# Post-norm residual of a hybrid decoder layer: multiply by the gain ahead of the rstd, pool chunks first in w_out, a shorter planner look-ahead

## The chip, the cores and the metric

The kernel runs on all 8 cores of one Trainium2 chip. Every core runs the same program on its own data: one prompt of 2048 tokens and 16 decode sequences of 8 tokens. Nothing is exchanged between cores. The metric is the device time in microseconds of the slowest core.

## The reference, cut to what matters

```python
# one layer; d_model 1024, d_ff 2816; prompt (8, 2048, 1024), sample (128, 8, 1024)
def _rms(x, g):
    y = x * rsqrt(mean(x * x, axis=-1) + 1e-6)
    return y * g

def _layer(x, c, ...):
    sh1, sc1, ga1, sh2, sc2, ga2 = split(silu(c) @ w_ada + b_ada)
    h = _rms(x, g_pre1) * (1 + sc1) + sh1
    u = h @ w_in                          # 1536 wide: xb 512, gb 512, pb 512
    xc = causal_dwconv(xb, w_conv, b_conv)             # 4 taps
    hr = rglru(xc, ...)                   # two block gates, then h = a*h + b over time
    lru_out = hr * gelu(gb)
    pz = multiscale_pool(pb) @ w_pool * pool_scale     # windows 2, 4, 8, 16
    m = concat([lru_out, pz]) @ w_out
    x = x + ga1 * _rms(m, g_post1)
    h2 = _rms(x, g_pre2) * (1 + sc2) + sh2
    up = causal_dwconv(h2 @ w_up, w_fconv, b_fconv)    # 3 taps, 5632 wide
    f = (gelu(up[:2816]) * up[2816:]) @ w_down
    x = x + ga2 * _rms(f, g_post2)
```

The same layer runs on the prompt (zero states) and on the sample (states given); the new states are outputs too.

## The kernel before

**Tiles.** The prompt is cut into 8 tiles of 256 tokens (two row halves of 128, `nsub` = 2), and the sample of 128 rows is the ninth tile. `tile(t, sample, phase)` has two parts. M is the mixer: load of x into `xres`, pre-norm and transposes to `hT`, w_in, convolution, gates, LRU scan, pooling, the eight chunks of `mixT` (0 to 3 from the LRU, 4 to 7 from the pool), w_out (L858), the first residual, and the second norm with its transposes into `h2T`. F is the FFN: 11 pairs of up-projection (L917, banks 0 and 1), convolution and gelu, and down-projection (L972, banks 4 to 7, left open over all pairs), then the second residual and the store of y. M uses banks 2 and 3 for all its matmuls; w_out writes both for the first row half, and again for the second.

**Order in the program.** M(0), then M(t+1) and F(t) for t = 0 to 6, the G1 vectors of the sample (`mk_G`), M(8), F(7), the G2 vectors, F(8). There are two `xres` buffers, so the load of x for M(t+2) waits for the store of y of F(t). `G_tm` holds the post-norm gain times the gate, row by row.

**Weights.** w_ada and, for F(0), w_up and w_down are read in float32 by software DMA (POOL queue) and cast; F(0) also stores them in bf16 in DRAM (`wscr`), from which F(1) to F(8) read them on the SP queue. There are three slots for w_up and four for w_down.

**The planner.** `S.op` and `S.dma` only record nodes, with the names (`R(...)`) that each reads and writes. Readers wait for the last writer of a name, writers for its readers and its last writer; a TensorE write behind a TensorE write of one name is only kept in order. `schedule` (L195 to L266) then simulates the engines with estimated durations, 1.5 us for every hand-on between engines and, for the Exp of `rstd_from`, 10 us more (`RSTD_LAT`). At each step it takes, over all engines, the ready node of the earliest start (in steps of 0.4 us), and of those the lowest in program order; on each engine it looks at no more than `LOOK` of the lowest ready nodes. The result is a fixed order for each engine, with semaphore waits; on the chip each engine works through its list in order.

**The residual** (`residual_update`, L636 to L649), for each row half: Square of the 1024 columns in PSUM with their sum (ACT, L642; its product goes to `tbuf` and is not used), Ln and Exp of that one column (`rstd_from`, L598 and L599), then on DVE `tbuf = ps * rstd * G` (L645) and `xr = tbuf + xr` (L648). M uses `xn[i]` as `tbuf`, F the one buffer `tmp_tm`. ACT loads a table when it goes from Gelu or Tanh to Exp or Ln and back.

## Time and profile before

| | |
|---|---|
| time, median of 2 runs | 1194.37 us (1192.54 to 1196.21) |
| the profiled execution | 1199.64 us, its slowest core's span 1198.1 us |
| granted TensorE clock, mean over the span | 0.845 (cores of the other die 0.862) |
| TensorE matmul busy | 828.4 us, 69% |
| VectorE busy | 700.1 us, 58% |
| ScalarE busy | 732.1 us, 61% |
| GpSimd busy | 158.0 us, 13% |
| DMA engines | nine tenths or more busy in every slice up to 300 us, about half after |

All is read on core 2, the slowest of the profiled execution. Times on the timeline are microseconds from the start of the span. A line is a line of the kernel printed above. PE is the matmul side of TensorE, ACT is ScalarE, DVE is VectorE. The arrow in a row names what ended the idle time before it.

### The profile page before, as it was taken

What the parts mean: (1) busy time and instruction counts of PE and PEld (TensorE: products, weight loads), DVE (VectorE), ACT (ScalarE), POOL (GpSimd) and SP (SyncE); (2) the same over time, 40 slices, a digit from 0 to 9 for tenths busy, and PEclk for the clock granted to TensorE, in tenths of its full rate; (3) what the DMA queues carried; (4) which work ended last, traced back from release to release, by engine and by line L of the source; (5) the groups of instructions that cost most, each with busy time, mean ns of one, the idle gap of its engine ahead of it and who ended that gap; (6) DMA issues with size and microseconds to landing.
All of it is one profiled execution on the core that took longest, in us unless ns stands there. A gap on an engine that the chain in (4) does not pass through costs nothing.

```text
span 1198.1 us, 22632 instructions; the slowest of 8 cores (1180.3 to 1198.1 us)
## 1 busy us (share of the span) xinstructions
PE 828.4 (69%) x6868; PEld 671.0 (56%) x6868; DVE 700.1 (58%) x1618; ACT 732.1 (61%) x1508; POOL 158.0 (13%) x389
## 2 busy tenths in 40 slices
PE   0044565665769876976997599589759975993374
PEld 0033354554548755864885488468537853892163
DVE  1012334454346775786687478757846774887574
ACT  1025354364356966795888479678957785676164
POOL 2001312121000110120011002101100120110031
PEclk9996687876668988997998799889979987997597
DMA  9999999999745635554564366446535642673085
GB/s 202 162 162 160 172 197 171 201 204 194 230 151 174 239 106 172 191 191 162 188 220 160 125 212 231 141 148 226 191 122 179 212 164 82 225 258 117 18 275 197
DMA packets 74967, 213.61 MB, mean 178 GB/s; under 512 B 4576, under 2 KB 39904, under 8 KB 61920
## 3 DMA queue, kind: packets, MB, share of 16 engines
q1 hardware_dynamic: 34128, 176.64, 44.5%
q0 software_dynamic: 40720, 35.52, 22.4%
q8 instruction: 57, 0.93, 0.3%
q14 instruction: 62, 0.51, 0.2%
HBM read 220.03 MB, written 27.64 MB: 207 GB/s over the span
## 4 chain that ended last, share of the span: by engine, by line
PE 42%; DMA 21%; ACT 13%; issue 11%; DVE 11%; POOL 0%; DVEq 0%; ACTq 0%; POOLq 0%; SPq 0%
PE ps L917 18%; DMA sb_wu<-w_ada 10%; PE ps L972 9%; DMA sb_wu<-w_up 9%; PE ps L858 5%; PE ps L618 4%; PE ps L711 4%; DVE sb_accT L949 2%; DVE sb_accG L949 2%; DVE sb_xn L645 1%; PE ps L757 1%; ACT sb_accT L943 1%; DVE sb_hr L843 1%; DMA sb_wu<-wscr 1%; ACT sb_xn L642 1%
## 5 line engine op out<-in xcount | busy, mean ns | idle before, releaser
L917 PE MATMUL ps<-sb_h2T,sb_wu 128*128 128x256 bf16 (+1 forms) x3168 | 396.7, 281 | 65.9 <-DMA sb_wu<-w_up 45.5
L917 PEld LDWEIGHTS ps<-sb_h2T,sb_wu 128*128 128x128 bf16 x3168 | 307.8, 103 | 122.5 <-issue 78.3
L972 PE MATMUL ps<-sb_wd,sb_fT 128*128 128x256 bf16 x1496 | 204.9, 291 | 49.4 <-DVE sb_fT L955 45.6
L949 DVE SCALAR_TENSOR_TENSOR sb_accT<-sb_extA,sb_vecs,sb_accT 128x256 f32<-128x256 f32 (+1 forms) x396 | 182.4, 466 | 43.3 <-ACT sb_accT L943 41.4
L949 DVE SCALAR_TENSOR_TENSOR sb_accG<-sb_extA,sb_vecs,sb_accG 128x256 f32<-128x256 f32 (+1 forms) x396 | 182.2, 467 | 35.4 <-ACT sb_accG L943 30.5
L972 PEld LDWEIGHTS ps<-sb_wd,sb_fT 128*128 128x128 bf16 x1496 | 153.1, 104 | 81.6 <-issue 56.1
L928 ACT COPY sb_extA<-ps 128x512 f32<-128x512 f32 x176 | 101.7, 583 | 73.3 <-PE ps L917 65.3
L618 PE MATMUL ps<-sb_ident,sb_xn 128*128 128x128 f32 x272 | 66.0, 365 | 87.1 <-DVE sb_xn L610 80.6
L858 PE MATMUL ps<-sb_w_out_sb,sb_mixT 128*128 128x256 bf16 x544 | 87.4, 322 | 46.7 <-DVE sb_mixT L850 31.0
L943 ACT ACTIVATE sb_accT<-sb_extA,sb_vecs 128x256 f32<-128x256 f32 (+1 forms) x198 | 113.6, 585 | 6.8 <-DVE sb_accT L949 3.1
L946 DVE TENSOR_SCALAR sb_accG<-sb_extA,sb_vecs 128x256 f32<-128x256 f32 (+1 forms) x99 | 39.9, 404 | 116.0 <-ACT sb_extA L928 77.9
L618 PEld LDWEIGHTS ps<-sb_ident,sb_xn 128*128 128x128 f32 x272 | 39.4, 181 | 107.5 <-issue 106.3
L858 PEld LDWEIGHTS ps<-sb_w_out_sb,sb_mixT 128*128 128x128 bf16 x544 | 60.7, 114 | 68.1 <-issue 52.8
L895 POOL COPY sb_state<-sb_extA 128x8 f32<-128x8 f32 x88 | 29.6, 336 | 472.6 <-ACT sb_extA L928 466.0
L955 DVE TENSOR_TENSOR sb_fT<-sb_accG,sb_accT 128x512 bf16<-128x512 f32 (+1 forms) x99 | 65.1, 659 | 31.0 <-ACT sb_accG L954 28.1
L711 PE MATMUL ps<-sb_hT,sb_w_in_sb 128*128 128x256 bf16 (+1 forms) x576 | 75.2, 287 | 3.1 <-ACT sb_gg L725 2.8
L511 PE MATMUL ps<-sb_silu_sb,sb_wu 128*128 128x17 bf16 x384 | 12.0, 175 | 92.0 <-DMA sb_wu<-w_ada 92.0
L622 ACT ACTIVATE sb_hT<-ps,sb_mod_fm,sb_scA 128x256 bf16<-128x256 f32 x64 | 33.4, 560 | 66.1 <-DVE sb_scA L530 43.7
L711 PEld LDWEIGHTS ps<-sb_hT,sb_w_in_sb 128*128 128x128 bf16 x576 | 57.9, 105 | 14.0 <-issue 4.1
L511 PEld LDWEIGHTS ps<-sb_silu_sb,sb_wu 128*128 128x128 bf16 x384 | 11.2, 102 | 95.1 <-issue 95.1
L943 ACT ACTIVATE sb_accG<-sb_extA,sb_vecs 128x256 f32<-128x256 f32 (+1 forms) x99 | 58.1, 587 | 8.8 <-DVE sb_accG L949 8.7
L954 ACT ACTIVATE sb_accG<-sb_accG 128x512 f32<-128x512 f32 (+1 forms) x99 | 58.8, 603 | 5.7 <-DVE sb_accG L949 5.2
(107 smaller groups left out, 1023.9 us busy)
## 6 DMA issues: line engine op xcount, KB each, us to landing
sb_wu<-wscr SPq DMA_DIRECT2D x88, 1024.0 KB, 5.7
sb_wd<-wscr SPq DMA_DIRECT2D x88, 512.0 KB, 4.8
sb_wu<-w_ada POOLq DMA_DIRECT2D x12, 1024.0 KB, 31.1
sb_wu<-w_up POOLq DMA_DIRECT2D x22, 512.0 KB, 26.0
wscr<-sb_wu SPq DMA_DIRECT2D x11, 1024.0 KB, 11.4
sb_xres<-xp SPq DMA_DIRECT2D x16, 512.0 KB, 3.5
yp<-sb_xres SPq DMA_DIRECT2D x16, 512.0 KB, 2.6
sb_wd<-w_down POOLq DMA_DIRECT2D x11, 512.0 KB, 25.9
```

The source lines that it names most:

```text
L618: S.op("pe", lambda e, c=c, i=i, bank=bank, off=off: e.transpose(out=ps[:, bank, off + i * 128: off + (i + 1) * 128], in_=xn[i][:, c * 128 ...
L622: S.op("act", lambda e, c=c, bank=bank, off=off: e.activation(out=dstT[:, c, 0:N], in_=ps[:, bank, off:off + N], func=AF.Identity, scale=s ...
L711: S.op("pe", lambda e, k=k, bank=bank, part=part, col0=col0: e.matmul(ps[:, bank, part * 256: part * 256 + N], lhsT=w_in_sb[:, k, col0:col ...
L858: S.op("pe", lambda e, i=i, k=k, half=half, lo=lo, qq=qq: e.matmul(ps[:, lo + half, qq * 256:(qq + 1) * 256], lhsT=mixT[:, k, i * 128:(i + ...
L917: S.op("pe", lambda e, h=h, jj=jj, k=k, b=banks[h], wu=wu: e.matmul(ps[:, b, jj * 256: jj * 256 + N], lhsT=wu[:, k, h, jj * 128:(jj + 1) * ...
L928: S.op("act", lambda e, ext=ext, b=b: e.copy(out=ext[:, :, 2:2 + TS], in_=ps[:, b, :].rearrange("p (j c) -> p j c", j=2)), reads=[r_ps[b]] ...
L943: S.op("act", lambda e, a3=a3, x3=x3, h=h, j=j: e.activation(out=a3, in_=x3[:, :, 2:2 + TS], func=AF.Identity, scale=v_ffn(h, j, 2), bias= ...
L946: S.op("dve", lambda e, a3=a3, x3=x3, h=h, j=j: e.tensor_scalar(out=a3, in0=x3[:, :, 2:2 + TS], scalar1=v_ffn(h, j, 2), scalar2=v_ffn(h, j ...
L949: S.op("dve", lambda e, a3=a3, x3=x3, h=h, j=j, k=k: e.scalar_tensor_tensor(out=a3, in0=x3[:, :, k:k + TS], scalar=v_ffn(h, j, k), in1=a3, ...
L954: S.op("act", lambda e, ei=ei: e.activation(out=accG[ei][:, :, 0:N], in_=accG[ei][:, :, 0:N], func=AF.Gelu_apprx_tanh), reads=[r_accG[ei]] ...
L955: S.op("dve", lambda e, ei=ei, fi=fi: e.tensor_tensor(out=fT[fi][:, :, 0:N], in0=accG[ei][:, :, 0:N], in1=accT[ei][:, :, 0:N], op=ALU.mult ...
L972: S.op("pe", lambda e, jj=jj, i=i, half=half, j=j, qq=qq: e.matmul(ps[:, 4 + 2 * i + half, qq * 256:(qq + 1) * 256], lhsT=fT[fi][:, jj, i ...
```

## The change

The planner's `LOOK` goes from 128 to 48. In w_out the eight chunks are taken in the order 4, 5, 6, 7, 0, 1, 2, 3. In the residual, Square writes its unused product to a buffer of its own (in M the first half of `hT`, in F the first half of the tile's `h2T`); DVE multiplies PSUM by `G` without the rstd; and one `scalar_tensor_tensor` then makes `xr = tbuf * rstd + xr`. Square and the multiply both write a new name, `r_pslock`, one for the whole kernel, which holds no data: it puts all Squares and multiplies of residuals in program order.

```diff
--- before.py
+++ after.py
@@ -209,7 +209,7 @@
         T = {e: 0.0 for e in ENGS}
         order = {e: [] for e in ENGS}
         done = 0
-        LOOK = 128
+        LOOK = 48
         cur_tset = [None]
         dma_pipe = [0.0]
         TL = 1.4
@@ -430,6 +430,7 @@
         r_exth = [[R("exth%d_%d" % (i, h)) for h in range(2)] for i in range(NE)]
         r_extb = [[R("extb%d_%d" % (i, h)) for h in range(2)] for i in range(NE)]
         r_hs = R("hs")
+        r_pslock = R("pslock")
         fT = [sb("fT%d" % i, [128, 2, 256], BF16) for i in range(NF)]; r_fT = [R("fT%d" % i) for i in range(NF)]
         ps = st.enter_context(nc.psum_tensor("ps", [128, 8, 512], F32)); r_ps = [R("ps%d" % b) for b in range(8)]
         r_wscr_u = [R("wscru%d" % s) for s in range(NPAIR)]
@@ -633,20 +634,21 @@
                     S.op("dve", lambda e, bi_b=bi_b, t3=t3, d3=d3: e.tensor_tensor(out=d3, in0=t3, in1=bi_b, op=ALU.add),
                          reads=[r_tmpS, r_bias], writes=[r_dstT[c]])
 
-        def residual_update(src_ps_lo, xr, r_xr, i, which, st_base, tbuf, r_tbuf):
+        def residual_update(src_ps_lo, xr, r_xr, i, which, st_base, tbuf, r_tbuf, jbuf, r_jbufs):
             lo = src_ps_lo
             src = ps[:, lo:lo + 2, :]
             ssq = stats[:, st_base + i:st_base + i + 1]
             rs = stats[:, st_base + 2 + i:st_base + 3 + i]
             r_ss, r_rs = r_stats[st_base // 4], r_stats[st_base // 4 + 1]
-            S.op("act", lambda e: e.activation(out=tbuf[:].rearrange("p (a b) -> p a b", a=2), in_=src, func=AF.Square, accum_out=ssq),
-                 reads=[r_ps[lo], r_ps[lo + 1]], writes=[r_tbuf, r_ss])
+            t2 = tbuf[:].rearrange("p (a b) -> p a b", a=2) if len(tbuf.shape) == 2 else tbuf
+            S.op("act", lambda e: e.activation(out=jbuf, in_=src, func=AF.Square, accum_out=ssq),
+                 reads=[r_ps[lo], r_ps[lo + 1]], writes=r_jbufs + [r_ss, r_pslock])
+            S.op("dve", lambda e: e.tensor_tensor(out=t2, in0=src, in1=G_tm[:, which, :].rearrange("p (a b) -> p a b", a=2), op=ALU.mult),
+                 reads=[r_ps[lo], r_ps[lo + 1], r_G[which]], writes=r_tbuf + [r_pslock])
             rstd_from(ssq, rs, r_ss, r_rs)
-            S.op("dve", lambda e: e.scalar_tensor_tensor(out=tbuf[:].rearrange("p (a b) -> p a b", a=2), in0=src, scalar=rs,
-                                                         in1=G_tm[:, which, :].rearrange("p (a b) -> p a b", a=2), op0=ALU.mult, op1=ALU.mult),
-                 reads=[r_ps[lo], r_ps[lo + 1], r_rs, r_G[which]], writes=[r_tbuf])
-            S.op("dve", lambda e: e.tensor_tensor(out=xr[:, i, :], in0=tbuf[:], in1=xr[:, i, :], op=ALU.add),
-                 reads=[r_tbuf, r_xr[i]], writes=[r_xr[i]])
+            S.op("dve", lambda e: e.scalar_tensor_tensor(out=xr[:, i, :].rearrange("p (a b) -> p a b", a=2), in0=t2, scalar=rs,
+                                                         in1=xr[:, i, :].rearrange("p (a b) -> p a b", a=2), op0=ALU.mult, op1=ALU.add),
+                 reads=r_tbuf + [r_rs, r_xr[i]], writes=[r_xr[i]])
 
         lru_i = [0]
         pair_n = [0]
@@ -853,14 +855,15 @@
                 for i in range(nsub):
                     lo = 2
                     for half in range(2):
-                        for k in range(8):
+                        for kk, k in enumerate((4, 5, 6, 7, 0, 1, 2, 3)):
                             for qq in range(2):
-                                S.op("pe", lambda e, i=i, k=k, half=half, lo=lo, qq=qq: e.matmul(
+                                S.op("pe", lambda e, i=i, k=k, kk=kk, half=half, lo=lo, qq=qq: e.matmul(
                                     ps[:, lo + half, qq * 256:(qq + 1) * 256], lhsT=mixT[:, k, i * 128:(i + 1) * 128],
                                     rhs=w_out_sb[:, k, half * 512 + qq * 256: half * 512 + (qq + 1) * 256],
-                                    start=(k == 0 and qq == 0), stop=(k == 7 and qq == 1)),
+                                    start=(kk == 0 and qq == 0), stop=(kk == 7 and qq == 1)),
                                      reads=[r_mixT[k], r_wout], writes=[r_ps[lo + half]])
-                    residual_update(lo, xr, r_xr, i, 0, 8, xn[i], r_xn[i])
+                    residual_update(lo, xr, r_xr, i, 0, 8, xn[i], [r_xn[i]],
+                                    hT[:, 0:4, :].rearrange("p (x y) b -> p x (y b)", x=2), [r_hT[c] for c in range(4)])
                 norm_transpose(xr, r_xr, nsub, N, sample, scB, r_scB, 24, r_mod[3], h2T[t % 2], r_h2T[t % 2], 16, use_m=True)
 
             if phase == "F":
@@ -959,7 +962,8 @@
                     emit_down(*pend.pop(0))
 
                 for i in range(nsub):
-                    residual_update(4 + 2 * i, xr, r_xr, i, 1, 24, tmp_tm, r_tmp)
+                    residual_update(4 + 2 * i, xr, r_xr, i, 1, 24, tmp_tm, [r_tmp],
+                                    h2T[t % 2][:, 0:4, :].rearrange("p (x y) b -> p x (y b)", x=2), [r_h2T[t % 2][c] for c in range(4)])
                     dsty = ys if sample else yp[t * TP + i * 128: t * TP + (i + 1) * 128, :]
                     S.dma("sp", lambda e, i=i, dsty=dsty: e.dma_start(out=dsty, in_=xr[:, i, :]), reads=[r_xr[i]], sem_res=r_xr[i], nbytes=524288)
 
```

## Rows read from the trace of the kernel before

**Rows 1.** The page: TensorE's busy time, and the chain that ended last, by line.

```profile
PE 828.4 (69%) x6868; PEld 671.0 (56%) x6868; DVE 700.1 (58%) x1618; ACT 732.1 (61%) x1508; POOL 158.0 (13%) x389
...
PE ps L917 18%; DMA sb_wu<-w_ada 10%; PE ps L972 9%; DMA sb_wu<-w_up 9%; PE ps L858 5%; PE ps L618 4%; PE ps L711 4%; DVE sb_accT L949 2%; DVE sb_accG L949 2%; DVE sb_xn L645 1%; PE ps L757 1%; ACT sb_accT L943 1%; DVE sb_hr L843 1%; DMA sb_wu<-wscr 1%; ACT sb_xn L642 1%
```

**Rows 2.** Windows: length, busy PE, PEld, DVE, ACT, POOL, clock, DMA, GB/s.

```profile
650.00:678.00 28.00, 15.45 (x92) 11.15 (x91) 13.34 (x15) 12.20 (x29) 0.00 (x0) 0.68 0.31 100
...
900.00:980.00 80.00, 69.18 (x613) 59.41 (x612) 60.32 (x141) 66.59 (x133) 11.60 (x33) 0.97 0.59 198
```

**Rows 3.** Timeline (start, length, engine, line), M(4) to F(4), the path.

```profile
649.83 4.42 PE L858 MATMUL ps<-sb_w_out_sb,sb_mixT 128*128 128x256 bf16 x20 [4.19 <-DVE sb_mixT L850]
...
654.35 1.02 ACT L642 ACTIVATE sb_xn<-ps 128x1024 f32<-128x1024 f32 x1 [2.88 <-PE ps L858]
...
655.54 1.28 ACT L598 ACT_TABLE_LOAD   x1
...
656.83 0.20 ACT L598 ACTIVATE sb_stats<-sb_stats 128x1 f32<-128x1 f32 x1
...
657.60 1.02 ACT L642 ACTIVATE sb_tmp_tm<-ps 128x1024 f32<-128x1024 f32 x1 [0.56 <-PE ps L972]
...
660.41 5.32 PE L858 MATMUL ps<-sb_w_out_sb,sb_mixT 128*128 128x256 bf16 x32 [2.47 <-DVE sb_xn L645]
...
665.82 1.02 ACT L642 ACTIVATE sb_xn<-ps 128x1024 f32<-128x1024 f32 x1 [2.99 <-PE ps L858]
...
672.02 1.22 DVE L648 TENSOR_TENSOR sb_xres<-sb_tmp_tm,sb_xres 128x1024 f32<-128x1024 f32 x1
...
678.05 0.63 PE L917 MATMUL ps<-sb_h2T,sb_wu 128*128 128x256 bf16 x2
```

**Rows 4.** Timeline, M(6) to F(6).

```profile
867.36 3.43 PE L858 MATMUL ps<-sb_w_out_sb,sb_mixT 128*128 128x256 bf16 x20
...
870.88 1.02 ACT L642 ACTIVATE sb_xn<-ps 128x1024 f32<-128x1024 f32 x1 [3.00 <-PE ps L858]
...
877.79 3.57 PE L972 MATMUL ps<-sb_wd,sb_fT 128*128 128x256 bf16 x16 [4.71 <-DVE sb_fT L955]
...
881.15 4.67 PE L858 MATMUL ps<-sb_w_out_sb,sb_mixT 128*128 128x256 bf16 x32
```

**Rows 5.** Timeline, M(2) to F(2).

```profile
436.53 0.47 ACT L815 ACTIVATE sb_mixT<-ps,sb_vecs 128x256 bf16<-128x256 f32 x1 [3.32 <-PE ps L813]
...
438.78 2.13 PE L858 MATMUL ps<-sb_w_out_sb,sb_mixT 128*128 128x256 bf16 x18
...
441.01 1.02 ACT L642 ACTIVATE sb_xn<-ps 128x1024 f32<-128x1024 f32 x1 [3.02 <-PE ps L858]
...
446.05 3.65 PE L858 MATMUL ps<-sb_w_out_sb,sb_mixT 128*128 128x256 bf16 x32 [0.42 <-DVE sb_xn L645]
...
449.80 1.02 ACT L642 ACTIVATE sb_xn<-ps 128x1024 f32<-128x1024 f32 x1 [1.32 <-PE ps L858]
...
453.06 1.23 DVE L648 TENSOR_TENSOR sb_xres<-sb_xn,sb_xres 128x1024 f32<-128x1024 f32 x1
```

**Rows 6.** Timeline, M(1) to F(1), beside the end of F(0).

```profile
304.60 1.02 ACT L642 ACTIVATE sb_xn<-ps 128x1024 f32<-128x1024 f32 x1 [3.08 <-PE ps L858]
...
309.11 5.92 PE L917 MATMUL ps<-sb_h2T,sb_wu 128*128 128x256 bf16 x32 [4.60 <-DMA sb_wu<-w_up]
...
319.46 1.28 DVE L645 SCALAR_TENSOR_TENSOR sb_xn<-ps,sb_stats,sb_G_tm 128x1024 f32<-128x1024 f32 x1
...
342.51 0.63 PE L917 MATMUL ps<-sb_h2T,sb_wu 128*128 128x256 bf16 x2
```

**Rows 7.** Timeline, M(8) with F(7)'s residual, and the end.

```profile
1098.60 1.28 DVE L645 SCALAR_TENSOR_TENSOR sb_tmp_tm<-ps,sb_stats,sb_G_tm 128x1024 f32<-128x1024 f32 x1
...
1118.37 4.17 PE L858 MATMUL ps<-sb_w_out_sb,sb_mixT 128*128 128x256 bf16 x20 [4.97 <-DVE sb_mixT L850]
...
1191.88 1.28 DVE L645 SCALAR_TENSOR_TENSOR sb_tmp_tm<-ps,sb_stats,sb_G_tm 128x1024 f32<-128x1024 f32 x1 [5.26 <-ACT sb_stats L599]
```

## The prediction

> **What bounds the kernel now.** I read the page of the slowest core first [rows 1]: no engine is busy over 70% of the span, so the time is made of stretches with different limits. The windows view splits them [rows 2]. In the middle of a prompt tile TensorE is busy 69.18 of 80 us, at a granted clock of 0.97; where one tile's FFN gives way to the next it is busy 15.45 of 28 us at 0.68 (most of it at the lower of its two levels), and VectorE and ScalarE are busy less than half. These handovers come eight times, after M(0) to M(7), and a shorter one after M(8). So I followed the timeline through one, from M(4) to F(4) (M is a tile's mixer part, F its FFN part) [rows 3]. It is one chain, and it is serial: TensorE gets the last mixT chunk of M(4) at 649.83; 20 matmuls of w_out; Square; table load; Ln and Exp of one column; the 1.28 us multiply (L645) that reads PSUM; only then, at 660.41, the 32 matmuls of the second row half, since both halves use banks 2 and 3; Square, Ln, Exp, multiply, add (L648); norm; transposes; the first L917 of F(4) at 678.05. That is 28.2 us, in which the rest of F(3) is done beside it.
>
> **LOOK 128 to 48.** The planner looks at the lowest 48 ready names of an engine. Matmuls into one bank are ordered one behind the other, so TensorE has at most one ready name per bank; counted over the planner's lists of the kernel before, no list ever holds more than 8 names. The cut does nothing: 0 us.
>
> **The order of k in w_out.** Before, k runs 0 to 7, and chunks 0 to 3 (LRU) are the late ones in M(4): the L858 row names L850, which writes them, as what it waited for. So 12 of 32 matmuls ran ahead and 20 stand behind chunk 3, 4.42 us [rows 3]. With 4 to 7 first, only k=3 is left, 4 matmuls, 0.9 us. 16 matmuls go from the path: 3.5 us here; in M(6), 20 in 3.43 us [rows 4], so 2.7. I take 3.0 for M(4) to M(7), whose LRU ends last. In M(2) and M(3) the pool chunk is last: 18 matmuls run in 2.13 us after L815 at 436.53 [rows 5]; with the new order 20 stand there. Nothing gained, and 0.2 lost.
>
> **Bank release.** Before, banks 2 and 3 come free after Square, Ln, Exp and the multiply by rstd. After, DVE multiplies by G alone and needs no rstd; it waits only for Square (both write r_pslock), and Ln and Exp run beside it. From Square's start: 1.19 until ACT is at its next instruction (654.35 to 655.54), 0.1 for the hand-on, the multiply, and 0.15 to PE. The multiply is a tensor_tensor from PSUM, which the trace does not show; nearest are L648 (tensor_tensor, SBUF, 1.23 [rows 5]) and L645 (PSUM, 1.28 [rows 6]). I take 1.28, sum 2.7 us. Before, from Square to the first matmul of the second half: 5.0 in M(2) [rows 5], 6.1 in M(4) [rows 3], 10.3 in M(6) [rows 4]. What goes beyond 5.0 is work of the old F that the planner put between: it has to be done somewhere, so I credit little of it. Bounds 2.3 and 7.6 per tile, taken 3.0.
> The rows put the table load at 655.54 for 1.28 us and Ln at 656.83, right behind it [rows 3]. The Trainium skill (ScalarE: Activation LUTs, What ACT_TABLE_LOAD costs) adds a drain of about 1380 ns to each switch, 2.66 us in all; by that page, as an estimate, 1.4 us more would be hidden in each handover with a switch, some 5 us in all. The trace does not show the drain, so the sum leaves it out.
>
> **The second half's residual.** After Square of i=1 stood multiply and add, 1.28 + 1.21; now the multiply runs beside Ln and Exp and one scalar_tensor_tensor is left. From Square to the end of the residual: in M(2), undisturbed, 449.80 to 454.29 (453.06 + 1.23), 4.5 us [rows 5]; new 1.3 + 1.28 + 0.07 + 1.28 = 3.9. In M(4) the chain from the second Square to F(4)'s first matmul is 12.2 [rows 3]; without F(3)'s two residual passes of DVE between, 2.5 of it would go. Bounds 0.6 and 2.5, taken 1.0. DVE's busy time does not change: two passes of 1024 before and after. The first half's add is off the path in both.
>
> **The new wait.** r_pslock is one name for all residuals, in program order. So the Squares and multiplies of F(t), which stand behind M(t+1)'s in the program, now wait for the second multiply of M(t+1). Before, F(3)'s first Square (657.60) ran ahead of M(4)'s second (665.82). Behind F's residual wait yp's DMA and the xres load of M(t+2). New, M(4)'s second multiply ends about 661 (649.83 + 0.9 + 0.1 + 2.7 + 4.7 for the second half + 2.6); F(3)'s Squares, multiplies and last passes follow, about 7 us, to 668, against 673.24 before (672.02 + 1.22) [rows 3]: no later. Behind the waiting Square on ACT is only what the planner puts there, and it plans this wait. The junk output of Square goes to hT or h2T, whose readers are done.
>
> **Handover M(0).** F(0) is fed by software DMA of w_up, in the chain with 9% of the span [rows 1]; an earlier start is given back. 0.
>
> **Handover M(1).** Square at 304.60, but the multiply only at 319.46, behind F(0) work that waited for weights (L917 at 309.11), and F(1) starts at 342.51 [rows 6]. In the planner's time an Exp costs 10 us more; so it placed the multiply far back in DVE's order, among F(0)'s. Now the multiply has no Exp ahead of it and the second half can run inside the DMA wait. If it gets there (done by 311), the chain can end at about 323: 19 us. If it still stands behind the pair that waits for DMA (its matmuls end at 315.0), it starts at 315 and not after the multiply at 320.7: 6 us. If the planner moves nothing, 1. Taken 10.
>
> **Handover M(8), the sample tile, and the end.** M(8) is limited by DVE: 64 short scans back to back, and F(7)'s two residuals (L645 and L648, 2.5 us each) stand among them, the first L645 at 1098.60 [rows 7]. The new wait moves these 5.0 us behind M(8)'s multiply. The k order takes 16 of 20 matmuls, 3.3 us; the last residual 0.7. Sum 9.0; but F(7)'s residual now shares DVE and ACT with the norm of M(8): 0 to 5 us back, taken 3. Net 6. At the very end the multiply of 1.28 us, which starts at 1191.88 [rows 7], hides under the table load ahead of Ln: 1.2 us.
>
> **Sum.** M(4) to M(7): 4 x (3.0 + 3.0 + 1.0) = 28. M(2), M(3): 2 x (3.0 + 1.0 - 0.2), less 0.8 each since the planner may turn which chunk is last: 6. M(1) 10, M(8) 6, end 1.2. Together 51 us. The profiled execution took 1199.64 us with a span of 1198.1, so it would be 1148.4; the median shown is 1194.37, 5.3 lower, which gives 1143.
>
> **The rivals.**
> *B, the handover is short but the tile is not.* F's leftover work (in M(6) 16 L972 run at 877.79, 10 us after w_out began [rows 4]) was done under the old chain; TensorE is busy 86% of the time outside the handovers [rows 2], so what is pushed out lengthens the tile. For it: the density. Against: in 28 us of handover PE has 12.5 us idle, DVE 14.7, ACT 15.8, more than the 7 I take. It keeps M(8), the end, half of M(1) and a quarter of the rest: 6 + 1.2 + 5 + 8.5 = 21; 1173.
> *C, the excess goes too.* The second half no longer waits behind F's leftovers, and the array does not fall to the lower level: the 32 matmuls took 5.32 us in M(4) at 0.68 granted and 3.65 in M(2) [rows 3, 5]. Then the release is worth the mean of the three shown, 7.1 - 2.7 = 4.4, in each of six handovers, the matmuls give 1 us more in four, and M(1) gives 19: 6 x 1.4 + 4 + 9 = 21 more, 1122. The Trainium skill (TensorE: Matmul & The Clock Gate, What's actually happening) says the array gets half of its pulses after being idle and all of them when busy; shorter idle would help by that page.
> *D, slower.* One mechanism: F(t)'s residual is late through r_pslock, and with it the xres load and M(t+2), whose LRU chain then ends after F(t+1) does, as M(8)'s does now: TensorE stands idle for it until 1118.37 [rows 7]. The 7 us taken per handover are lost once F's residual ends 7 us later than now (680 instead of 673 in M(4)); to be 2% slower it would have to end 12 us later, in each of seven tiles. My timing has it 5 us earlier, so this needs the planner to set M(t+1)'s second half far back. At that point the time is 1218 or more; a mild case gives 1200.
> *E, the k order turns against it.* If the pool chunk is last everywhere, 16 more matmuls of 0.11 stand behind it: 3.0 + 1.8 lost in four tiles against the sum, 1162. I count it within the forecast's own range.
>
> **Chances.** Forecast 0.60 (own range 1130 to 1163), B 0.18, C 0.15, D 0.07. Two per cent is 1170.5 and 1218, about what a measurement of this kernel can tell from no change. Faster by over 2%: 0.60 + 0.15 + a little of B = 0.77. Slower: most of D, 0.05. Within: 0.18. Range 1118 to 1177: it takes in B and C, and leaves out D and the tails.
>
> **What would show it.** In the timeline of the new kernel: right or wrong on k, 4 matmuls of w_out (not 20) between the last L850 and Square; on bank release, the second half's matmuls less than 3.5 us after Square's start, while Ln and Exp run; on the wait, F(t)'s Squares behind M(t+1)'s second multiply and the xres load no later; in M(8), no wide DVE pass among the scans; from w_out's last chunk to the first L917 some 21 us in place of 28 in M(4). The forecast is wrong if the handovers shrink but the stretches of 70 to 80 us between them grow (B), if the second half still starts over 5 us after Square (the planner's order), or if TensorE waits for the transposes of a late M (D).

## The result

| | |
|---|---|
| kernel before | 1199.76 us, median of 13 runs |
| changed kernel | 1188.52 us, median of 14 runs |
| ratio | 0.9889, 95% interval 0.9854 to 0.9924 |
| its profiled execution | 1179.1 us, span of the slowest core (core 1) 1177.5 us |

The medians are over all runs; the ratio is taken over those in which no die was in the slower state, so it is not the quotient of the two medians. The change is worth 1.1%, about 13 us by the ratio, where 51 were forecast. The page of the changed kernel shows the same picture as [rows 1], with TensorE's busy time 18 us lower:

```profile
PE 810.5 (69%) x6868; PEld 661.2 (56%) x6868; DVE 699.2 (59%) x1618; ACT 720.0 (61%) x1501; POOL 168.3 (14%) x389
...
PE ps L920 17%; DMA sb_wu<-w_ada 11%; PE ps L976 9%; DMA sb_wu<-w_up 8%; PE ps L860 5%; PE ps L713 4%; PE ps L619 3%; DVE sb_accT L952 2%; ACT sb_h2T L644 1%; DVE sb_xres L649 1%; DVE sb_accG L952 1%; DMA yp<-sb_xres 1%; ACT sb_accT L946 1%; DVE sb_xn L646 1%; DMA sb_xres<-xp 1%
```

Windows (same columns as [rows 2]): the handover from M(4) to F(4) and a stretch behind it.

```profile
646.00:669.00 23.00, 9.72 (x74) 7.28 (x71) 13.00 (x14) 13.15 (x29) 0.00 (x0) 0.79 0.44 137
890.00:970.00 80.00, 74.48 (x653) 63.37 (x652) 60.90 (x144) 66.62 (x135) 14.59 (x33) 0.99 0.62 207
```

So some handovers are what was forecast. The timeline from M(4) to F(4) on core 1, against [rows 3]:

```profile
647.05 0.60 PE L860 MATMUL ps<-sb_w_out_sb,sb_mixT 128*128 128x256 bf16 x4
647.74 1.02 ACT L644 ACTIVATE sb_hT<-ps 128x1024 bf16<-128x1024 f32 x1 [2.99 <-PE ps L860]
...
650.40 3.65 PE L860 MATMUL ps<-sb_w_out_sb,sb_mixT 128*128 128x256 bf16 x32 [2.75 <-DVE sb_xn L646]
...
663.64 1.28 DVE L649 SCALAR_TENSOR_TENSOR sb_xres<-sb_tmp_tm,sb_stats,sb_xres 128x1024 f32<-128x1024 f32 x1
...
668.56 0.64 PE L920 MATMUL ps<-sb_h2T,sb_wu 128*128 128x256 bf16 x2
```

Four matmuls stand behind the last chunk in place of 20, the second half starts 2.66 us after Square's start in place of 6.06, and the first L920 comes 21.5 us after the last chunk in place of 28.2. But others are not. The timeline from M(2) to F(2), against [rows 5]:

```profile
424.58 3.00 PE L860 MATMUL ps<-sb_w_out_sb,sb_mixT 128*128 128x256 bf16 x26
427.68 1.02 ACT L644 ACTIVATE sb_hT<-ps 128x1024 bf16<-128x1024 f32 x1 [3.55 <-PE ps L860]
428.97 1.22 DVE L646 TENSOR_TENSOR sb_xn<-ps,sb_G_tm 128x1024 f32<-128x1024 f32 x1 [3.46 <-ACT sb_hT L644]
429.33 1.28 ACT L599 ACT_TABLE_LOAD   x1
430.34 5.32 PE L860 MATMUL ps<-sb_w_out_sb,sb_mixT 128*128 128x256 bf16 x32 [2.75 <-DVE sb_xn L646]
430.63 0.20 ACT L599 ACTIVATE sb_stats<-sb_stats 128x1 f32<-128x1 f32 x1
...
435.75 1.02 ACT L644 ACTIVATE sb_hT<-ps 128x1024 bf16<-128x1024 f32 x1 [4.63 <-PE ps L860]
437.04 1.22 DVE L646 TENSOR_TENSOR sb_xn<-ps,sb_G_tm 128x1024 f32<-128x1024 f32 x1 [6.25 <-PE ps L976]
438.18 1.27 DVE L649 SCALAR_TENSOR_TENSOR sb_xres<-sb_xn,sb_stats,sb_xres 128x1024 f32<-128x1024 f32 x1
438.42 1.02 ACT L644 ACTIVATE sb_h2T<-ps 128x1024 bf16<-128x1024 f32 x1 [1.54 <-DVE sb_xn L646]
439.62 0.30 ACT L599 ACTIVATE sb_stats<-sb_stats 128x1 f32<-128x1 f32 x2
439.70 1.23 DVE L646 TENSOR_TENSOR sb_tmp_tm<-ps,sb_G_tm 128x1024 f32<-128x1024 f32 x1 [0.24 <-ACT sb_h2T L644]
...
441.22 1.28 DVE L649 SCALAR_TENSOR_TENSOR sb_xres<-sb_tmp_tm,sb_stats,sb_xres 128x1024 f32<-128x1024 f32 x1 [0.29 <-ACT sb_stats L600]
442.42 1.28 DVE L649 SCALAR_TENSOR_TENSOR sb_xres<-sb_xn,sb_stats,sb_xres 128x1024 f32<-128x1024 f32 x1
```

Read it from 430.63. The first half's rstd is ready at 431, but its last pass (L649) runs only at 438.18, behind the second half's multiply (437.04). The Ln of the second half comes at 439.62, 2.85 us after its Square (435.75 + 1.02), and then F(1)'s multiply and last pass stand ahead of M(2)'s. From Square to the end of M(2)'s residual: 435.75 to 443.70, 7.95 us, where the prediction had 3.9 and the kernel before 4.5 [rows 5].

**The ledger.** One core's timeline is one sample, so every kernel below is read in the same way: means over the eight cores of its profiled execution, in us. A handover runs from the last mixT chunk of M(t) to the first up matmul of F(t), a stretch from there to the last chunk of M(t+1). Where stretches are given as a sum over six, they are those ahead of the handovers of M(2) to M(7).

| handovers of M(2) to M(7), sums over six | before | after | forecast change | change |
|---|---|---|---|---|
| w_out behind the last chunk | 25.7 | 18.1 | about -10 | -7.6 |
| until the second half's first matmul | 43.4 | 18.3 | -18 | -25.1 |
| second half's matmuls | 25.8 | 27.2 | 0 | +1.4 |
| last matmul to last residual pass | 30.4 | 49.3 | -6 | **+18.9** |
| norm, to the first up matmul | 36.7 | 40.7 | 0 | +4.0 |
| sum | 162.0 | 153.6 | -34 | -8.4 |

The mean end of the cores went from 1189.1 to 1172.1, -17.0. That is one execution of each kernel, and a little more than the 13 us of the ratio. Of the 17.0, -10.2 is there by the last chunk of M(2) (428.5 to 418.3): F(1) starts 3.5 earlier and the stretch behind it is 6.6 shorter; M(1)'s handover itself is as long as before (41.8 and 42.0). From there to the last chunk of M(7) nothing is gained: the five handovers of M(2) to M(6) are 6.8 shorter, the five stretches behind them 6.6 longer, and a tile takes 109.24 in place of 109.29. The last -6.6 are M(7)'s handover (-1.6), the stretch to M(8)'s last chunk (-3.7), M(8)'s handover (-0.9) and the rest (-0.3).

### The profile page after: what moved, and what is told of

Its sections match the earlier page's. It is cut to its first block, busy times and chain, and to the rows that moved or that the text cites. A ratio compares the mean times of both kernels' runs of the same rounds, so it can differ in the third digit from the quotient of the medians.

```text
span 1177.5 us, 22641 instructions; the slowest of 8 cores (1164.7 to 1177.5 us)
## 1 busy us (share of the span) xinstructions
PE 810.5 (69%) x6868; PEld 661.2 (56%) x6868; DVE 699.2 (59%) x1618; ACT 720.0 (61%) x1501; POOL 168.3 (14%) x389
## 4 chain that ended last, share of the span: by engine, by line
PE 40%; DMA 22%; ACT 14%; DVE 12%; issue 11%; POOL 1%; DVEq 0%; ACTq 0%; SPq 0%; POOLq 0%
PE ps L920 17%; DMA sb_wu<-w_ada 11%; PE ps L976 9%; DMA sb_wu<-w_up 8%; PE ps L860 5%; PE ps L713 4%; PE ps L619 3%; DVE sb_accT L952 2%; ACT sb_h2T L644 1%; DVE sb_xres L649 1%; DVE sb_accG L952 1%; DMA yp<-sb_xres 1%; ACT sb_accT L946 1%; DVE sb_xn L646 1%; DMA sb_xres<-xp 1%
## 5 line engine op out<-in xcount | busy, mean ns | idle before, releaser
L920 PE MATMUL ps<-sb_h2T,sb_wu 128*128 128x256 bf16 (+1 forms) x3168 | 391.1, 279 | 69.6 <-DMA sb_wu<-w_up 47.4
L920 PEld LDWEIGHTS ps<-sb_h2T,sb_wu 128*128 128x128 bf16 x3168 | 307.3, 102 | 123.4 <-issue 82.2
L976 PE MATMUL ps<-sb_wd,sb_fT 128*128 128x256 bf16 x1496 | 199.6, 287 | 28.5 <-DVE sb_fT L958 25.4
L976 PEld LDWEIGHTS ps<-sb_wd,sb_fT 128*128 128x128 bf16 x1496 | 150.9, 102 | 57.3 <-issue 33.8
L860 PE MATMUL ps<-sb_w_out_sb,sb_mixT 128*128 128x256 bf16 x544 | 80.1, 307 | 44.5 <-DVE sb_mixT L852 16.2
L898 POOL COPY sb_state<-sb_extA 128x8 f32<-128x8 f32 x88 | 33.1, 376 | 461.1 <-ACT sb_extA L931 421.7
L860 PEld LDWEIGHTS ps<-sb_w_out_sb,sb_mixT 128*128 128x128 bf16 x544 | 57.6, 109 | 63.9 <-issue 52.1
L713 PE MATMUL ps<-sb_hT,sb_w_in_sb 128*128 128x256 bf16 (+1 forms) x576 | 70.7, 276 | 3.0 <-ACT sb_gg L727 2.6
L713 PEld LDWEIGHTS ps<-sb_hT,sb_w_in_sb 128*128 128x128 bf16 x576 | 55.9, 101 | 11.4 <-issue 3.8
```

The lines of the kernel that those rows point to most:

```text
L713: S.op("pe", lambda e, k=k, bank=bank, part=part, col0=col0: e.matmul(ps[:, bank, part * 256: part * 256 + N], lhsT=w_in_sb[:, k, col0:col ...
L860: S.op("pe", lambda e, i=i, k=k, kk=kk, half=half, lo=lo, qq=qq: e.matmul(ps[:, lo + half, qq * 256:(qq + 1) * 256], lhsT=mixT[:, k, i * 1 ...
L920: S.op("pe", lambda e, h=h, jj=jj, k=k, b=banks[h], wu=wu: e.matmul(ps[:, b, jj * 256: jj * 256 + N], lhsT=wu[:, k, h, jj * 128:(jj + 1) * ...
L976: S.op("pe", lambda e, jj=jj, i=i, half=half, j=j, qq=qq: e.matmul(ps[:, 4 + 2 * i + half, qq * 256:(qq + 1) * 256], lhsT=fT[fi][:, jj, i ...
```

## The experiments

Each ratio is to the kernel before, run beside it on the same chip. The runs came in five groups on different chips (e1 to e4, e5 to e8, e9 to e12, e13 to e16, e17 and e18), on which the kernel before took 1193 to 1202 us; the changed kernel itself was run in none of them. A comparison with its 0.9889, or between groups, is therefore one of two ratios, and a few tenths of a per cent between them are not read.

**The parts.** LOOK alone was not run: with nothing but `LOOK = 48`, the planner gives every engine the same list, line for line, as before. The other two parts were, each without the other: e1 is the kernel before with the new order of k, e2 the changed kernel with the old one.

```diff
-for kk, k in enumerate((4, 5, 6, 7, 0, 1, 2, 3)):
+for kk, k in enumerate(range(8)):                      # e2
```

> The kernel before with the new order of k in w_out alone. Theory S (the gain of the handovers is lost again at the second half's residual): the k order is free of that loss, 3 us in each handover whose LRU ends last, 8 to 12 us in all, ratio 0.990 to 0.993 to the kernel before; 4 matmuls of w_out behind the last mixT chunk. Theory T (throughput: what a handover gives up, the stretch between handovers takes back): ratio 1.00.

> The new kernel with the old order of k, so the split residual alone. Theory S: 2 to 3 us gained per handover at the bank release, 3 lost at the second half, so nothing in the six middle handovers; 10 from M(1), 5 from M(8): ratio 0.985 to 0.99. Theory T: the same as the whole change, 0.989, with M(1) and M(8) as its only sources.

Measured: e1 0.9926 (0.9898 to 0.9954), e2 0.9904 (0.9877 to 0.9931). The order of k alone brings 9 us; on top of the new residual nothing that can be told (0.9904 against 0.9889): the handovers are 5.8 shorter (159.4 to 153.6), the stretches 9.7 longer (494.9 to 504.6). In e1 w_out behind the last chunk falls from 25.7 to 7.5. In the changed kernel it is 18.1: in M(4), M(5) and M(7), where the LRU ends last, 1.3, 2.8 and 0.7, and in M(2), M(3) and M(6) 4.0, 6.0 and 3.1, for there a pool chunk is last. M(6) on core 1:

```profile
863.62 0.45 ACT L817 ACTIVATE sb_mixT<-ps,sb_vecs 128x256 bf16<-128x256 f32 x1
...
864.22 3.00 PE L860 MATMUL ps<-sb_w_out_sb,sb_mixT 128*128 128x256 bf16 x26 [1.00 <-ACT sb_mixT L817]
```

A pool chunk (L817) is what w_out waits for, 5.3 us after the last LRU chunk in the mean. Before, the LRU ended last in M(6), and it still does in e1 (by 3.1 us) and in e2 (by 1.2 us), which have one part of the change each. Only the plan made for both parts turned this round; neither part asks for it.

**Two names that tie the halves and the tiles together.** e3 gives the sum and the rstd of each row half names of their own, e4 gives M's and F's residuals a lock each, e7 does both.

```diff
-            r_ss, r_rs = r_stats[st_base // 4], r_stats[st_base // 4 + 1]
+            r_ss, r_rs = r_half[which][i]              # e3, e7
...
-        r_pslock = R("pslock")
+        r_pslock = [R("pslock%d" % w) for w in range(2)]   # e4, e7: r_pslock[which]
```

> The new kernel, but each row half has its own planner names for its sum and its rstd, so that Ln and Exp of the second half need not wait for the first half's last pass to have read rstd. Theory S: 1.3 to 2.5 us less in each of seven handovers, 9 to 17 us, ratio 0.975 to 0.981 to the kernel before. Theory T: 0.989 as the whole change, stretches longer by what the handovers lose.

> The new kernel with two r_pslock names, one for M's residuals and one for F's, so F(t)'s no longer wait for M(t+1)'s second multiply. If the new wait costs in the six middle handovers (F's passes stand between M's multiply and M's last pass), it gives 1 to 2.5 us each, 6 to 15 us, but F(7)'s residual goes back among the scans of M(8), 5 us lost: ratio 0.98 to 0.99. If the wait costs nothing: 0.993, only the 5 us of M(8) lost.

> The new kernel with both repairs, names per half and a lock each for M and F, at RSTD_LAT 10. Alone they gave 0.983 and 0.982. Theory S: both act on the same 3 us behind the second half, so they add only in part: 0.975 to 0.982. Theory T: each was a chance re-ordering, the sum may be anything from 0.975 to 0.995.

Measured: e3 0.9826 (0.9801 to 0.9850), e4 0.9818 (0.9794 to 0.9841), e7 0.9656 (0.9604 to 0.9709). e3 shortens the step from last matmul to last residual pass from 49.3 to 39.4, as its cause asks, but the norm (45.6) and w_out (23.0) take it back: handovers 152.8, stretches 504.0, against 153.6 and 504.6. e4 has handovers of 158.1, longer than the changed kernel's, and its whole gain in the stretches, 487.4 in place of 504.6. e7 has 151.0 and 484.6. What the two names cost by themselves is therefore not read from these three; the list edit below was made for that.

**The planner's latency for Exp.** In the planner the Exp in `rstd_from` costs 10 us more. With that the first half's last pass is, in its time, far later than the second half's multiply, so it plans the multiply first. e5 is the changed kernel with 2 in place of 10, e6 the kernel before with 2, e8 is e7 with 2.

```diff
-RSTD_LAT = 10.0
+RSTD_LAT = 2.0
```

> The new kernel with the planner's extra for the Exp of the rstd (RSTD_LAT) at 2 us in place of 10, nothing else. The first half's last pass then stands between the two multiplies in DVE's order. Theory S: from the last matmul of the second half to the end of its last pass 4 to 5 us in place of 8, so 15 to 25 us less over the handovers, ratio 0.97 to 0.978 to the kernel before. Theory T: 0.989 as the whole change.

> The kernel before with RSTD_LAT at 2 us. It tells how much of the run above is the planner's figure by itself. Theory S: the multiply by rstd is no longer planned 10 us late, a part of the excess over 5 us at the bank release goes (0 to 3 us per handover) and M(1) gains up to 10: ratio 0.975 to 0.995. Theory T: 1.00.

> The new kernel with names per half, a lock each for M and F, and RSTD_LAT 2. Theory S: the second half's residual at 4 to 5 us, the release at 2.8, the k order kept: 0.965 to 0.978. Theory T: 0.98 to 0.99.

Measured: e5 0.9691 (0.9643 to 0.9738), e6 0.9970 (0.9936 to 1.0004), e8 0.9765 (0.9720 to 0.9810). In e5 the first half's last pass stands between the two multiplies, the residual step falls to 34.8, w_out to 13.3, and a tile takes 105.64; it is 2.0% faster than the changed kernel (0.9691 to 0.9889). Its norm grows from 40.7 to 49.3. On the kernel before the same constant leaves the time as it was, but not the plan: handovers of 171.5 in place of 162.0, the residual step 44.9 in place of 30.4, stretches 493.1 in place of 504.6. But e8, with all three, is slower than e7 with two: its stretches are 501.4 against 484.6. The constant moves the whole plan, not only that pass.

**The list itself.** So the cause was taken by itself. e9 leaves the planner's lists of the changed kernel as they are and moves four instructions of each first residual; TensorE's, GpSimd's and SyncE's lists are identical. e10 is the same edit on e7.

```diff
+        for a in range(0, len(rm) - 1, 2):
+            (_, _, m0, _, _, l0), (_, s1, m1, ln1, ex1, l1) = rm[a], rm[a + 1]
+            if order["dve"].index(l0) > order["dve"].index(m1):
+                put("dve", l0, m1, False)   # last pass of half 1 ahead of multiply 2
+            put("dve", l1, m1, True)        # last pass of half 2 right behind it
+            put("act", ln1, s1, True)       # Ln, Exp right behind Square 2
+            put("act", ex1, ln1, True)
```

> The new kernel with its finished lists edited by hand, in M's residuals alone: on DVE the first half's last pass goes ahead of the second multiply and the second half's last pass right behind it; on ACT Ln and Exp of the second half go right behind its Square. The lists of PE, POOL and SP stay as they are. Theory S: from the last matmul of the second half to the end of its last pass 4.1 us in place of 8.0 to 8.6, so 4 us less in each of six handovers, 24 us, if nothing gives it back: ratio 0.969. Theory T: F's residual and with it M(t+2) come later, the stretches grow by as much: 0.985 to 0.99.

> The same edit of the lists on the kernel with names per half and a lock each for M and F (0.966). Its second half's residual takes 8 us too. Theory S: 3 to 4 us less per handover, ratio 0.945 to 0.95. Theory T: 0.965.

Measured: e9 0.9795 (0.9753 to 0.9837), e10 **0.9611 (0.9570 to 0.9651)**, the fastest kernel of this study, better than both kernels of the case. M(2) in e9, on its slowest core:

```profile
431.30 1.28 DVE L666 SCALAR_TENSOR_TENSOR sb_xres<-sb_xn,sb_stats,sb_xres 128x1024 f32<-128x1024 f32 x1 [0.51 <-ACT sb_stats L615]
...
435.63 1.02 ACT L659 ACTIVATE sb_hT<-ps 128x1024 bf16<-128x1024 f32 x1 [4.50 <-PE ps L877]
...
436.89 0.20 ACT L614 ACTIVATE sb_stats<-sb_stats 128x1 f32<-128x1 f32 x1
...
438.24 1.28 DVE L666 SCALAR_TENSOR_TENSOR sb_xres<-sb_xn,sb_stats,sb_xres 128x1024 f32<-128x1024 f32 x1
...
448.81 0.63 PE L937 MATMUL ps<-sb_h2T,sb_wu 128*128 128x256 bf16 x2
```

From Square to the end of the residual it is now 435.63 to 439.52, 3.89 us: the 3.9 of the prediction. Over six handovers the step falls from 49.3 to 25.5, -23.8. The cause of the +18.9 is shown by that. But the first L937 comes only 9.3 us after the residual's end: the norm grows from 40.7 to 54.7, because all of F's residual now stands inside M's norm. F's wide DVE passes take 13.0 us of the residual step and 17.1 of the norm in the changed kernel, and 0.2 and 29.8 in e9. Net, the handovers lose 9.7 (153.6 to 143.9) and the stretches grow by 1.7. The ratio goes from 0.9889 to 0.9795, 11 us; the mean end of the cores only from 1172.1 to 1168.1, since F(1) starts 4.7 us later than in the changed kernel.

In the kernel before those passes took 3.4 and 13.2 us of the two steps, 16.6 together against 30.1 in the changed kernel and 30.0 in e9. There the first half of F's residual ran under the second half's matmuls. M(4), to be read with [rows 3], whose 32 matmuls run from 660.41 to 665.73:

```profile
661.50 1.28 DVE L645 SCALAR_TENSOR_TENSOR sb_tmp_tm<-ps,sb_stats,sb_G_tm 128x1024 f32<-128x1024 f32 x1
...
662.89 1.23 DVE L648 TENSOR_TENSOR sb_xres<-sb_tmp_tm,sb_xres 128x1024 f32<-128x1024 f32 x1
```

In the changed kernel `r_pslock` forbids that, and all four of F's passes come behind M's second multiply, in each of the six tiles. The name is not the only reason: e4, where M and F have a lock each, still has 30.0 us of F's passes there.

On e7 the same edit shortens the handovers from 151.0 to 144.6, but the intervals of e10's 0.9611 and e7's 0.9656 overlap, and 0.945 to 0.95 was expected if the handover counted in full.

**All the way.** e13 puts the second norm's Squares, Ln, Exp and multiplies ahead of F's residual too; e14 does that to e7. If a handover is a chain that stands alone, this is the largest gain of all.

```diff
+            prev = ex1
+            for j in range(ns + 2):          # the norm's Squares, Ln, Exp on ACT
+                put("act", n0 + j, prev, True); prev = n0 + j
+            prev = l1
+            for j in range(ns):              # the norm's multiplies on DVE
+                put("dve", n0 + ns + 2 + j, prev, True); prev = n0 + ns + 2 + j
```

> The lists of e9 with one more edit: Squares, Ln and Exp of the second norm go right behind the second half's Exp on ACT, and its two multiplies right behind the second half's last pass on DVE, so M's whole chain stands ahead of F's residual. Theory S: the 14 us that came back between the last pass and the first L917 go, the handovers are 25 to 30 us shorter than in the new kernel as planned, ratio 0.963 to 0.972. Theory T (F's residual, the xres load and M(t+2) come later by what M gains): 0.98 to 0.99, with longer stretches.

> The same full edit on the kernel with names per half and a lock each. Theory S: 12 to 15 us less than e10's 0.961, 0.948 to 0.952. Theory T: 0.96 to 0.965.

Measured: e13 1.0065 (1.0042 to 1.0088), e14 0.9773 (0.9750 to 0.9795). e13 has the shortest handovers of all, 133.4 in place of 153.6, and is slower than the kernel before: its stretches are 541.7 in place of 504.6, a tile takes 112.79. e14 does the same to e10, in the small: handovers 134.8 in place of 144.6, stretches 507.6 in place of 483.5. The waits of e13 (wait: us in total, times, longest) name what is late, first the changed kernel's row, then e13's:

```profile
ACT sb_xn L607 <- DMA sb_xres<-xp: 14.5, 4, 9.4
```

```profile
ACT sb_xn L635 <- DMA sb_xres<-xp: 41.6, 13, 10.2
```

and the timeline of e13 shows where it stands:

```profile
569.31 1.06 ACT L635 ACTIVATE sb_xn<-sb_xres 128x1024 f32<-128x1024 f32 x1 [1.33 <-DMA sb_xres<-xp]
...
570.82 0.33 SPq L722 DMA_DIRECT2D sb_xres<-xp  x1
...
575.96 1.06 ACT L635 ACTIVATE sb_xn<-sb_xres 128x1024 f32<-128x1024 f32 x1 [5.50 <-DMA sb_xres<-xp]
...
577.02 0.57 ACT L961 COPY sb_extA<-ps 128x512 f32<-128x512 f32 x1
...
577.73 8.88 PE L950 MATMUL ps<-sb_h2T,sb_wu 128*128 128x256 bf16 x64 [7.37 <-ACT sb_stats L624]
```

The load of the second half of x for the next M is issued at 570.82, when the store of y has released its buffer; the pre-norm's Square waits 5.5 us for it on ACT, F's first eviction of PSUM (L961) is queued behind that Square, and TensorE, whose banks 0 and 1 it would free, stands idle for 7.37 us.

**Is it the load?** e17 has the lists of e13 without the stores of y of prompt tiles 0 to 6, which hold the buffer back; e18 is the changed kernel without the same stores. Neither writes that part of y, so they are probes and not kernels to use, and each also lacks the stores' own DMA traffic.

> The lists of e13, but the stores of y of prompt tiles 0 to 6 are left out (these outputs are not produced), so the xres load waits for F's last pass alone and is issued 3 to 5 us earlier. The lists of PE, ACT and DVE are the same. Theory L: ACT's waits for the load fall from 41.6 to some 20 us, the stretches shrink by 3 to 5 us each, ratio from 1.0065 to 0.98 to 0.99. Theory T (the order itself, or throughput): 1.00 to 1.007 as e13.

> The new kernel with the same stores left out and its own lists. Theory L: there the load lands just before ACT comes to it, so little is gained: 0.98 to 0.989. If the load were the limit of the new kernel too: 0.97 or less.

Measured: e17 0.9726 (0.9704 to 0.9748), e18 0.9826 (0.9803 to 0.9848). With the same lists as e13, e17 is 3.4% faster; the two loads go out together, and the Squares that wait for them run one behind the other:

```profile
556.38 3.12 SPq L731 DMA_DIRECT2D sb_xres<-xp  x2
...
562.69 1.05 ACT L644 ACTIVATE sb_xn<-sb_xres 128x1024 f32<-128x1024 f32 x1
...
563.92 1.06 ACT L644 ACTIVATE sb_xn<-sb_xres 128x1024 f32<-128x1024 f32 x1
```

The waits for that load fall from 41.6 us in 13 to 10.0 in 1. The stretches fall from 541.7 to 500.6. So what e13 lost was the load's lateness; the missing traffic by itself is worth no more than the 0.6% that e18 gains on the changed kernel. Between e17 and e18, both without stores, the handovers differ by 16.3 us (135.3 and 151.7) and the time by 1.0%, 12 us (mean ends 1157.0 and 1167.7, 10.6 us): a shorter handover is worth about two thirds of its length or more once the load is early. In the changed kernel itself the load is only just in time: without the stores it gains at most 0.6% (0.9826 to 0.9889).

**How much is the plan's own scatter?** The constant again, moved by 1 us up and down: no step of either theory needs it to be 9, 10 or 11, so what it changes is the rest of the plan. e11 and e12 are the changed kernel, e15 and e16 the kernel before.

> The new kernel with RSTD_LAT 9 in place of 10: a small change of the planner's figures that repairs nothing, to see how far a new plan alone moves the time. If plans scatter little: 0.986 to 0.992. If they scatter as the repairs did: anywhere from 0.97 to 1.00.

> The new kernel with RSTD_LAT 11, the other sham. The same two expectations: 0.986 to 0.992, or 0.97 to 1.00. With the run before it gives the size of chance in a plan, against which the repairs are to be read.

> The kernel before with RSTD_LAT 9, a sham. If the plan of the kernel before was an ordinary one: 0.99 to 1.01. If it was a lucky one, and the new kernel's an unlucky one: 1.01 or more.

> The kernel before with RSTD_LAT 11, the other sham: the same expectations, 0.99 to 1.01 or 1.01 and more.

| RSTD_LAT | 9 | 10 | 11 |
|---|---|---|---|
| before | 0.9980 (0.9960 to 1.0001) | 1 | 0.9996 (0.9978 to 1.0014) |
| changed | 0.9985 (0.9956 to 1.0013) | 0.9889 (0.9854 to 0.9924) | 0.9803 (0.9759 to 0.9846) |

The changed kernel's time goes by 0.9 to 1.0% either way with a constant that means nothing at this size; its residual step (46.9, 49.3, 55.8) even goes against the time. The mean of the three is 0.989, that of the kernel before 0.999, so about 1% is what the change brings over plans. With 0.9% between one plan and the next, three plans do not tell that 1% well from nothing. The plan of 11 differs from the other two in the time from w_in's start to the last chunk of M, 51.2 us in place of 57.3 and 57.2 (means over M(3) to M(7)); in e4 it is 53.7, in e7 51.7. What in a plan makes it 51 or 57 was not found. The plan of 9 loses elsewhere: M(1)'s handover is 6.4 us longer than in the changed kernel and the stretch to M(2) 11.4 longer.

## Why the prediction was wrong

**Right.** *LOOK* costs nothing. *Bank release*: the second half starts 2.7 us after Square, as worked out, and what went beyond 5.0 in the kernel before went too: 25.1 saved over six where 18 were credited, near C's term of 26 (6 x 4.4). *The order of k*, as a term: 12 taken over M(4) to M(7), 10.2 found; 2.0 lost in M(2) and M(3), 2.6 found. Not rival E: the pool chunk is last in three tiles, not everywhere. *The new wait*: F(3)'s residual ends at 664.92 in M(4), before 673.24, no later, as said. *M(8)*: 6 taken, 4.6 found, 3.7 of it ahead of the last chunk: F(7)'s passes are gone from among the scans, which had held them at 1098.60 [rows 7]. e4, which lets them back among the scans, has 108.2 us there in place of 102.1. The timeline of the changed kernel:

```profile
1093.18 2.27 DVE L845 TENSOR_TENSOR_SCAN sb_hr<-sb_thr,sb_state,sb_thi 128x8 f32<-128x8 f32 x7 [0.17 <-POOL sb_state L849]
...
1099.38 1.01 PE L860 MATMUL ps<-sb_w_out_sb,sb_mixT 128*128 128x256 bf16 x4 [5.22 <-DVE sb_mixT L852]
...
1101.78 1.22 DVE L646 TENSOR_TENSOR sb_xn<-ps,sb_G_tm 128x1024 f32<-128x1024 f32 x1 [2.54 <-ACT sb_hT L644]
...
1104.31 1.23 DVE L646 TENSOR_TENSOR sb_tmp_tm<-ps,sb_G_tm 128x1024 f32<-128x1024 f32 x1 [1.31 <-ACT sb_h2T L644]
```

*The end*: 1.2 taken, 0.3 found.

**Right in size by luck: M(1).** 10 were taken, and 10.2 are there by the last chunk of M(2). But not by the way described. On core 1 the second half does not run inside the DMA wait: it starts at 310.21, behind the matmuls that waited for w_up until 306.42, and ends at 314.43, between the two cases of the text:

```profile
306.42 4.00 PE L920 MATMUL ps<-sb_h2T,sb_wu 128*128 128x256 bf16 x18 [9.79 <-DMA sb_wu<-w_up]
...
310.21 4.22 PE L860 MATMUL ps<-sb_w_out_sb,sb_mixT 128*128 128x256 bf16 x32
...
328.20 1.28 DVE L649 SCALAR_TENSOR_TENSOR sb_xres<-sb_xn,sb_stats,sb_xres 128x1024 f32<-128x1024 f32 x1
...
335.71 0.63 PE L920 MATMUL ps<-sb_h2T,sb_wu 128*128 128x256 bf16 x2
```

The last pass comes 13.8 us after those matmuls, so that the chain that was to end at about 323, if the second half was done by 311, ends at 335.7. In the means M(1)'s release is 4.3 shorter (17.3 to 13.0) and its residual step 6.6 longer (8.2 to 14.8). The 3.5 us come from ahead of it (the stretch F(0) to M(1), 128.9 to 123.2, less 2.8 that M(0)'s handover lost), the 6.6 mostly from M(2)'s own time from w_in to the last chunk, 62.1 to 55.9.

**The step that failed first: the second half's residual.** The prediction had 3.9 us from Square to the last pass and -1.0 per tile; it was about 8 us, +18.9 over six. The text used the planner's 10 us for an Exp once, in M(1), as a reason for which DVE would place a multiply late, and not in the other tiles, where the same 10 us push the *first* half's last pass behind the second multiply. `r_rs` is one name for both halves, so Ln and Exp of the second half may not run until that pass has read the rstd; and in that gap F's multiply and last pass are planned. In the old residual the multiply itself needed the rstd, and in all six tiles the first half was finished ahead of the second multiply. e9 moves those instructions alone and gets the 3.9 us and -23.8. Of the 25.6 us by which six handovers missed their forecast (-8.4 against -34), this term is 24.9, the norm 4.0, the order of k 2.4, the second half's matmuls 1.4, and the bank release gives 7.1 back.

**With it, an overlap put at nothing: F's residual beside the norm.** The sum had the norm unchanged, and for the new wait it asked only whether F's residual ends later than before, not what it takes from M on DVE and ACT; a price for that sharing (3 us) stands in M(8) alone. But F's passes between the second half's last matmul and the first up matmul went from 16.6 to 30.1 us over six. That is why e9 gets 23.8 us in the residual step and gives 14.0 back in the norm. The edits of the lists show how much of the miss this ordering makes: the handovers go from 153.6 to 143.9 (e9) and 133.4 (e13, where F's passes come behind the norm's as well), against 128 forecast. That is 20.2 of the 25.6 us. What the forecast asked for, short handovers at an unchanged pace of the rest, is nearest in e17, and it measured 0.9726, 33 us.

**The step that failed behind it: a handover is not a lone chain.** The sum took each microsecond off a handover off the kernel. "The 7 us taken per handover" stood on F(t)'s residual being no later, and the text checked that for the planned lists, where it holds (664.92). It did not ask how much margin the load has. The loop is: F(t)'s residual, store of y, load of x for M(t+2), its pre-norm on ACT, with F(t+1)'s evictions queued behind. It is rival D's mechanism, but D looked for it only in a residual later than now, and took the handover's gain for safe otherwise. e13 shows what happens where the rest of the loop keeps its pace and the handover does not: against the kernel before, 28.6 us off the handovers (162.0 to 133.4) and 37.1 onto the stretches. In the changed kernel the wait for the load costs little (at most e18's 0.6%), so this step is the reason why further shortening fails, and a small part of the missing 38 us.

**The rest.** From M(2) to M(7), 6.8 us came off the handovers and 6.6 went into the stretches. That has the shape of rival B, but not its size (a quarter kept of some 34) nor for certain its reason: B spoke of F's leftover work, and the busy TensorE of the stretches. Against that stand e9, which over the six tiles keeps 8 of 9.7 us, and e17 against e18, where some 11 to 12 of 16.3 are kept. C's other term, faster matmuls at the higher clock level, came in M(4) (3.65 in place of 5.32) and went in M(2) (5.32 in place of 3.65): +1.4 over six. The granted clock was 1.00 during the matmuls that took 3.65 us and 0.68 in the mean during those that took 5.32, before and after alike. The time from w_in to the last chunk, over M(3) to M(7), is 57.24 in place of 56.00 a tile, and sham changes of the plan move it by more than that. So the 6.6 us are most likely the plan's, and this is argued, not shown.

The forecast's range held the plan's scatter nowhere. Here it was 0.9 to 1.0% to each side, some 11 us, for the changed kernel, and 0.2% for the kernel before; a forecast for a kernel whose lists are planned anew needs such a term.

## What to carry to other kernels

Where a planner orders the engines, a shorter dependency is only leave to reorder: write down, for each instruction that becomes free, what the planner's own constants and shared names will put ahead of it, in every tile and not in the one where it is striking. Before counting a shorter chain as gain, follow the loops that pass through the buffers it frees (here residual, store, load, next norm), and find their margin; where there is none, moving work ahead of them makes the kernel slower. And test a plan-changing edit beside a sham change of a constant; here that moved the time by nearly as much as the edit did.

## What the runs showed of the hardware

The prediction took 1.28 us for the multiply from PSUM, from a neighbour. The multiply from PSUM and the last pass, in the changed kernel, grouped by line and form (busy us, mean ns of one | idle before):

```profile
L649 DVE SCALAR_TENSOR_TENSOR sb_xres<-sb_xn,sb_stats,sb_xres 128x1024 f32<-128x1024 f32 x17 | 21.7, 1278 | 5.4 <-ACT sb_stats L600 5.4
L646 DVE TENSOR_TENSOR sb_xn<-ps,sb_G_tm 128x1024 f32<-128x1024 f32 x17 | 20.8, 1224 | 54.8 <-ACT sb_hT L644 38.8 <-PE ps L976 16.0
```

The `tensor_tensor` from PSUM takes 1224 ns, no more than the one from SBUF before (1.23 us, L648 [rows 5]). The 1.28 us belong to `scalar_tensor_tensor` with a per-partition scalar, from SBUF now as from PSUM before. So 1.28 was the wrong neighbour for the multiply, by 0.05 us. The Trainium skill (VectorE: DVE Perf Modes, The TRN2 errata) gives a float32 `tensor_tensor` of N columns (N + 151)/0.96 ns, 1224 at 1024 columns, which agrees; its table there has 62 cycles more for a PSUM source than for one in SBUF, some 65 ns, and that does not show in these rows.

The switch of ACT's table costs what the prediction's sum had: the load at 429.33 for 1.28 us and Ln at 430.63, 0.02 behind its end. No drain shows between them. Over all cores the next ACTIVATE starts 11 to 13 ns behind each of the 640 table loads of the kernel before and the 584 of the changed one.
